# A two-layer decoder trunk with 32 experts: 32 slots per expert in four groups of TensorE, the overflow branch in mid-layer, and the next mixer's weights fetched as slots come free

## What was changed

The capacity goes from 64 to 32 slots. Gate/up and down products are cut into four column groups, each on a quarter of the width. `sel` of four experts is now 128 wide, so one gather serves four experts with 128 columns. The hidden rows come out with 128 partitions (4 quarters x 32 slots) and are turned in one transpose; `selw` is repeated four times, and the scatter runs in four row groups, one for each quarter, after each expert instead of each pair. The overflow branch is tested ahead of expert 16 rather than after the last one. The mixer weights of layer 1 are issued one by one as the slots of the last experts come free, and the down weights are laid out on the host with 16 KB in a row per partition.

```diff
-CAP = 64
+CAP = 32
+Q = P // CAP
...
-        OVER = 6
-        PAIRS_DONE = NE // 2 - 1
+        TURN_OVER = 16
+        OVER_N = TURN_OVER + LAG - 1
...
-        w_down = [A["w_expert_down"][l].rearrange("e (h p b) d -> p e h (b d)", h=2, b=2) for l in range(LAYERS)]
+        w_down = [A["w_expert_down"][l].rearrange("e p q d -> p e (q d)") for l in range(LAYERS)]
...
+                    if n == OVER_N:
+                        over(l, n, u)          # the queue's side of the branch; reloads expert n's slots after it
                 if l == 0:
-                    sp.wait_ge(ES[0]["gu_done"], NE - 2)
-                    conv_tile(0)
-                    sp.wait_ge(ES[0]["down_done"], NE - 2)
-                    conv_tile(1)
-                    sp.wait_ge(ES[0]["gu_done"], NE - 1)
-                    conv_tile(2)
...
+                    for j, (freed, count) in enumerate((("gu_done", 2), ("down_done", 2), ("gu_done", 1), ("gu_done", 1),
+                                                        ("down_done", 1), ("gu_done", 0))):
+                        sp.wait_ge(ES[0][freed], NE - count)
+                        conv_tile(j)
+                    for j in range(2):
+                        if j == 1:
+                            sp.wait_ge(ES[0]["down_done"], NE)
+                        sp.dma_start(... w_out_conv ...).then_inc(ld_mix1[6 + j], 16)
...
             def gather(S, q, j):
...
-                for k in range(nk):
+                for k in range(4):
                     for t in range(NT):
-                        last = pe.matmul(bank[bk][:, k * w:(k + 1) * w], hn_k[:, t, k0 + k, :],
-                                         sel[q % 2][:, t, e0 * CAP:e0 * CAP + w], start=(t == 0), stop=(t == NT - 1))
+                        last = pe.matmul(bank[bk][:, k * P:(k + 1) * P], hn_k[:, t, k0 + k, :], sel[q % 2][:, t, :],
+                                         start=(t == 0), stop=(t == NT - 1))
...
             gate_up:
-                    for half in range(2):
-                        last = pe.matmul(bank[0][half * CAP:(half + 1) * CAP, :], x[:, k, :],
-                                         both[:, k, :, half * 256:half * 256 + 256],
-                                         start=(k == 0), stop=(k == KD - 1))
+                    for c in range(Q):
+                        last = pe.matmul(bank[0][c * CAP:(c + 1) * CAP, 0:256], x[:, k, :],
+                                         both[:, k, :, c * P:(c + 1) * P], start=(k == 0), stop=(k == KD - 1))
...
+            def turn(S, n, b, w):
+                before(pe, S["hidT_ready"], n, 1)
+                for t in range(NT):
+                    pe.transpose(bank[1][:, (1 + t) * P:(2 + t) * P], w[:, t, :], ident)
+                pe.wait_ge(S["hid_ready"], n + 1)
+                pe.transpose(bank[1][:, 0:P], hid[b], ident).then_inc(S["turn_done"], 1)
+
+            def add_back(S, n, b, start, stop):
+                pe.wait_ge(S["y_ready"], n + 1)
+                for t in range(NT):
+                    for c in range(Q):
+                        r = slice(c * CAP, (c + 1) * CAP)
+                        last = pe.matmul(bank[4 + c][:, t * 256:(t + 1) * 256], turned[b][r, (1 + t) * P:(2 + t) * P],
+                                         rows[b][r, :], start=start and t == 0, stop=stop and t == 1)
+                last.then_inc(S["acc_done"], 1)
...
             down:
-                for c in range(4):
-                    for half in range(2):
-                        last = pe.matmul(bank[3][half * CAP:(half + 1) * CAP, :], ... 512 columns ...)
+                for f in range(4):
+                    for c in range(Q):
+                        last = pe.matmul(bank[3][c * CAP:(c + 1) * CAP, 0:256], turned[b][:, f * CAP:(f + 1) * CAP],
+                                         ring[:, d, f * D + c * 256:f * D + c * 256 + 256], start=(f == 0), stop=(f == 3))
...
             experts:
                 for n in range(NE):
+                    if n == TURN_OVER:
+                        pe.wait_ge(RS["route_ready"], l + 1)
+                        overflow(pe, before_it, body, after_it)
...
+                    gate_up(S, n, xT[q % 2][:, :, j * CAP:(j + 1) * CAP], (g, up), ld_gu[u], turns * 32, gu_half[l])
+                    if j % 2 == 0 and q + 1 < NB:
+                        gather(S, q + 1, j // 2)
+                    if j == 0:
+                        pe.wait_ge(S["selw_ready"], q + 1)
+                    turn(S, n, n % 2, selw[:, :, j * P:(j + 1) * P])
+                    if n > 0:
+                        add_back(S, n - 1, (n - 1) % 2, n == 1, False)
+                    pe.wait_ge(ld_down[u], turns * 16)
+                    down(S, n, n % 2, d)
+                add_back(S, NE - 1, (NE - 1) % 2, False, True)
```

More of the change, by code:

```diff
@@ L109, in build @@
         cv = stage[:, 1028:1540].rearrange("p (b t) -> p b t", b=2)
[L111 to L121, removed]
+        xT = [stage[:, 1024 * b:1024 * b + 1024].rearrange("p (k j) -> p k j", k=KD) for b in range(2)]
+        hid = [stage[:, 2048 + 128 * b:2176 + 128 * b] for b in range(2)]
+        turned = [stage[:, 2304 + 384 * b:2688 + 384 * b] for b in range(2)]
+        rows = [stage[:, 3072 + 256 * b:3328 + 256 * b] for b in range(2)]
+        selw = stage[:, 3584:4608].rearrange("p (t j) -> p t j", t=NT)
+        gate = stage[:, 4608:4672].rearrange("p (t e) -> p t e", t=NT)
+        rank = stage[:, 4672:4736].rearrange("p (t e) -> p t e", t=NT)
+        over_sel = stage[:, 4736:4800].rearrange("p (t j) -> p t j", t=NT)
+        over_selw = stage[:, 4800:5056].rearrange("p (t j) -> p t j", t=NT)
+        sel = [keep[:, 7168 + 256 * b:7424 + 256 * b].rearrange("p (t j) -> p t j", t=NT) for b in range(2)]
         rt = keep[:, 6144:8192]
@@ L223, in overflow @@
                         body(e * (ROUNDS - 1) + (r - 1), e, r)
+                if after_it:
+                    after_it()
         w_in0 = A["w_in_even"][0].rearrange("(p k) n -> p k n", k=KD)
@@ L302, in conv_tile, with over, body @@
                              ).then_inc(ld_mix1[j], 16)
-            for l in range(LAYERS):
[L305 to L313, removed]
+            def over(l, n, u):
+                g, up, d = slots(l, u)
+                turns = n // LAG + 1 + l * ((NE - u + LAG - 1) // LAG)
+                sp.wait_ge(RS["route_ready"], l + 1)
+                sp.wait_ge(ES[l]["down_done"], TURN_OVER)
+                def body(m, e):
+                    before(sp, OS[l]["down_done"], m, 1)
+                    load_whole(w_gate, l, e, g, [ld_over[l]] * 2)
+                    load_whole(w_up, l, e, up, [ld_over[l]] * 2)
+                    load_dn(l, e, d, ld_over[l])
+                count = sp.value_load(flag[0:1, 0:1], min_val=0, max_val=SEQ)
+                with sp.If(count > CAP):
+                    for half in range(2):
+                        sp.wait_ge(ld_gu[u][half], turns * 32)
+                    sp.wait_ge(ld_down[u], turns * 16)
+                    body(0, 0)
+                    with sp.Fori(1, NE) as e:
+                        body(e * (ROUNDS - 1), e)
+                    sp.wait_ge(OS[l]["down_done"], NE * (ROUNDS - 1))
+                    load_whole(w_gate, l, n, g, [ld_over[l]] * 2)
+                    load_whole(w_up, l, n, up, [ld_over[l]] * 2)
+                    load_dn(l, n, d, ld_over[l])
+                    sp.wait_ge(ld_over[l], (NE + 1) * 80)
+            for l in range(LAYERS):
                 for n in range(LAG):
@@ L346, in _ @@
                     load_dn(l, n, d, ld_down[u])
+                    if n == OVER_N:
+                        over(l, n, u)
                 if l == 0:
-                    sp.wait_ge(ES[0]["gu_done"], NE - 2)
-                    conv_tile(0)
-                    sp.wait_ge(ES[0]["down_done"], NE - 2)
-                    conv_tile(1)
-                    sp.wait_ge(ES[0]["gu_done"], NE - 1)
-                    conv_tile(2)
[L355 to L370, removed]
+                    for j, (freed, count) in enumerate((("gu_done", 2), ("down_done", 2), ("gu_done", 1), ("gu_done", 1),
[5 more added lines that the diff above has]
+                            sp.wait_ge(ES[0]["down_done"], NE)
+                        sp.dma_start(ring[:, 7 + j, :].rearrange("p (c n) -> p c n", c=4),
+                                     A["w_out_conv"][0].rearrange("(c p) n -> p c n", p=P)[:, 4 * j:4 * j + 4, :]
+                                     ).then_inc(ld_mix1[6 + j], 16)
             for t in range(NT):
@@ L414, in gather @@
             def gather(S, q, j):
-                bk, e0, ne, k0, nk = piece(q, j)
-                w = ne * CAP
+                bk, k0 = piece(q, j)
                 if j == 0:
@@ L449, in gate_up @@
                 last.then_inc(S["gu_done"], 1)
[L451 to L459, removed]
+            def turn(S, n, b, w):
                 before(pe, S["hidT_ready"], n, 1)
                 for t in range(NT):
```

(174 more changed lines are left out.)

57 lines of the change are left out of this document (22 added, 35 removed).

## The program it belongs to

```python
def hier_moe(h, ...):                       # 256 tokens, d = 1024
    g_prob = softmax(x2 @ w_rg + b_rg)      # 4 groups, the best one is kept
    g_w, grp = top_k(g_prob, 1)
    e_logits = (x2 @ w_re + b_re)[that group]          # 8 experts per group
    top_p, top_i = top_k(softmax(e_logits), 2)
    gate = g_w * top_p / sum(top_p)         # 256 x 2 = 512 (token, expert) pairs, 32 experts
    ...
    # per expert e, over its tokens xb (width 1024 -> 512 -> 1024):
    hb = silu(xb @ w_g[e]) * (xb @ w_u[e])
    y  = hb @ w_d[e]
    # y * gate is summed back into the rows of its tokens

def conv_mixer(h, w_in, conv_w, w_out):     # the mixer of layer 1
    b_gate, c_gate, z = split(h @ w_in, 3)
    return (b_gate * causal_conv3(c_gate * z)) @ w_out
```

## Where the time went without the edit

| | |
|---|---|
| median of 3 runs | 1296.25 us (1293.96 to 1296.92) |
| profiled execution | 1295.24 us, span 1293.3 us |
| TensorE matmul busy | 1222.1 us, 94% |
| VectorE, ScalarE busy | 277.7 us, 197.5 us |
| HBM read | 436.91 MB, mean 339 GB/s over the span |
| gate and up matmuls (L444) | 450.5 us for 2048 |
| down matmuls (L478) | 233.8 us for 1024 |
| mixer of layer 1, matmuls (L736) | 85.3 us for 384 |
| start of gate/up of two successive experts | 404.70 and 419.26 us |

### Profiler output for the unedited kernel

One profiled execution on the slowest core, in us unless ns is written; L12 is line 12 of the kernel. 1 busy time (PEld: TensorE's weight loads), 2 busy tenths in 40 slices (PEclk: granted clock), 3 DMA queues, 4 the chain that ended last, 5 costly groups with the idle time before them and its releaser, 6 DMA issues.

```text
span 1293.3 us, 12649 instructions
## 1 busy us (share of the span) xinstructions
PE 1222.1 (94%) x5338; PEld 577.4 (45%) x5338; DVE 277.7 (21%) x488; ACT 197.5 (15%) x381; POOL 69.6 (5%) x35
## 2 busy tenths in 40 slices
PE   7895999999999999999969999999999999999996
PEld 4542645434443344333328875543344343434432
DVE  7999432100110011000012223210001000100000
ACT  5211311111111111111120001111111111111110
POOL 2755000000000000000000000000000000000000
PEclk9898999999999999999988999999999999999998
DMA  9120765999999999999995425499999999999990
GB/s 352 60 104 27 316 268 209 423 421 421 422 421 420 421 421 422 422 422 421 417 336 222 194 84 241 192 422 421 422 421 421 422 420 421 421 421 421 421 404 35
DMA packets 69661, 438.87 MB, mean 339 GB/s; under 512 B 6368, under 2 KB 8416, under 8 KB 20320
## 3 DMA queue, kind: packets, MB, share of 16 engines
q1 hardware_dynamic: 69600, 437.98, 82.5%
HBM read 436.91 MB, written 1.05 MB: 339 GB/s over the span
## 4 chain that ended last, share of the span: by engine, by line
PE 85%; DVE 8%; DVEq 3%; issue 2%; ACT 1%; DMA 0%; ACTq 0%; SPq 0%
PE psum L444 34%; PE psum L478 18%; PE psum L424 9%; PE psum L468 9%; PE psum L736 7%; PE psum L702 1%; DVEq L1108 1%; DVE ring L1114 1%; PE psum L456 1%; DVEq L1105 1%; PE psum L752 1%; PE psum L746 1%; DVE ring L1106 1%; PE psum L667 1%; DVE ring L1103 1%
## 5 line engine op out<-in xcount | busy, mean ns | idle before, releaser
L444 PE MATMUL psum<-ring,stage 128*64 128x512 f32 x2048 | 450.5, 592 | 0.6 <-DVE stage L907 0.5
L444 PEld LDWEIGHTS psum<-ring,stage 128*64 128x64 f32 x2048 | 148.7, 137 | 290.4 <-issue 290.4
L478 PE MATMUL psum<-ring,stage 128*64 128x512 f32 x1024 | 233.8, 598 | 1.0 <-issue 1.0
L898 DVE TENSOR_TENSOR stage<-stage,psum 128x256 f32<-128x256 f32 x64 | 27.0, 421 | 756.8 <-ACT stage L1214 756.8
L478 PEld LDWEIGHTS psum<-ring,stage 128*64 128x64 f32 x1024 | 68.2, 136 | 156.8 <-issue 156.8
L468 PE MATMUL psum<-keep,stage 128*128 128x512 f32 x256 | 124.6, 612 | 13.8 <-issue 13.8
L424 PE MATMUL psum<-keep 128*128 128x256 f32 (+1 forms) x576 | 127.0, 367 | 2.7 <-DVE keep L883 1.9
L1235 ACT ACTIVATE keep<-psum 64x512 f32<-64x512 f32 x128 | 75.8, 592 | 308.5 <-PE psum L478 307.7
L424 PEld LDWEIGHTS psum<-keep 128*128 128x128 f32 x576 | 95.1, 190 | 57.4 <-issue 46.6
L736 PE MATMUL psum<-keep,ring 128*128 128x256 f32 x384 | 85.3, 386 | 0.8 <-DVE keep L782 0.8
L1214 ACT ACTIVATE stage<-psum 128x256 f32<-128x256 f32 x64 | 24.6, 384 | 378.4 <-PE psum L444 378.4
(11 more groups left out here) (191 smaller groups left out, 597.3 us busy)
## 6 DMA issues: line engine op xcount, KB each, us to landing
ring<-in_w_expert_gate SPq DMA_DIRECT2D x128, 1024.0 KB, 16.3
ring<-in_w_expert_up SPq DMA_DIRECT2D x128, 1024.0 KB, 17.8
ring<-in_w_expert_down SPq DMA_DIRECT2D x64, 2048.0 KB, 16.5
ring<-in_w_in_conv SPq DMA_DIRECT2D x6, 2048.0 KB, 19.4
ring<-in_w_in_even SPq DMA_DIRECT2D x2, 2048.0 KB, 12.5
ring<-in_w_out_even SPq DMA_DIRECT2D x2, 2048.0 KB, 10.8
ring<-in_w_out_conv SPq DMA_DIRECT2D x2, 2048.0 KB, 19.3
ring<-in_w_in_even SPq DMA_DIRECT2D x2, 1536.0 KB, 16.3
```

The lines of the kernel that those rows point to most:

```text
L444: last = pe.matmul(bank[0][half * CAP:(half + 1) * CAP, :], x[:, k, :], both[:, k, :, half * 256:half * 256 + 256], start=(k == 0), stop=( ...
L478: last = pe.matmul(bank[3][half * CAP:(half + 1) * CAP, :], hidT[b][:, c % 2, (c // 2) * CAP:(c // 2 + 1) * CAP], slot2(d)[:, c // 2, (c % ...
L898: dve.tensor_tensor(hid[b], hid[b], bank[0][:, 256:512], ALU.mult).then_inc(S["hid_ready"], 1)
```

## Forecast, written ahead of the run

The prediction saw DMA and TensorE tied before, and each layer bound by its weight transfer (64 x 14.9 us) after. Layer tails and starts gave 1296.3 - 25 - 24 - 6 + 2 = 1243 us, between 1228 and 1262 us.

## On the chip

The edit saved 4.4% of the run time.

The changed kernel takes 1238.06 us (median of 4 runs, 1237.77 to 1240.05) against 1296.01 us before in the same comparison: a ratio of 0.9558, 95% interval 0.9546 to 0.957. The profiled execution has a span of 1236.0 us, 57.3 us under the 1293.3 us of before.

A forecast was written before the change was run, and what follows sets the result against it.

The forecast's parts named there:

- A tie that isn't one: Both expert layers before the change: DMA at 14.9 us per expert and TensorE at 14.6 us were called equally full.
- The matrix work: Per expert on TensorE: gate and up from 6.9 to about 3.4 us, down from 3.6 to 1.8, expert some 8 us.
- The tail behind the last landing: End of each expert layer: the stretch from last weights landed to the sum shrinks, gaining 25 us in layer 0, 24 in layer 1.
- The order of work: End of layer 0: 6.7 us of branch idle was counted inside the 29 us tail, of which 25 us go.
- The start of a layer: Start of each expert layer, where transfers still pause: slots come free sooner, gaining 3 us a layer.
- The 2 us to be given back: A lower clock on a TensorE that idles, and the reordered tail, may take back 2 us.
- The other side: Expert layers: some expert has over 32 tokens, so the overflow branch runs, about 3000 us; chance of any slower result 0.08.

## Afterwards

### Why the prediction was right

**The cause.** Before, TensorE set the pace in both expert layers, at 14.6 us per expert. The transfer took slightly longer, 14.9 us for an expert's 6.29 MB at 421 GB/s, but up to three experts' weights were loaded ahead, and this lead was only used up in part: a down tile landed 11.7 us after its issue from 225 to 300 us and 26.2 us after it at the end of layer 0, where its product began 37 us after the issue. With one sixth of the expert weights left out the kernel before took 1295.8 us, ratio 1.0002: bytes didn't count. After the change they do: with the same cut the changed kernel took 1105.1 instead of 1238.1 us. The change took TensorE's chain of an expert from 14.6 to some 8 us; 5.1 us of that cut are the gate/up and down products with four column groups side by side. So a layer now ends where its transfer ends, and most of the stretch that lay behind the last landing is gone: 28.3 us became 3.7 us in layer 0. Chains of some 14 us would have done nearly as well: with the gate/up matmuls in the slower order the kernel took 1251.7 us, in one run.

**A tie that isn't one.** The prediction read from a DMA share of 1.01 and a TensorE busy for 100 of 100 us that both were full, and from the landing times that the weights were ahead at a layer's end. That was the step that mattered. Busy shares alone don't tell which gives way; the waits do. The queue that issues the loads waited for TensorE, 382 us ahead of down loads and 366 us ahead of gate/up loads; of TensorE's own waits from 225 to 1240 us none was for a load. After the change the queue waits 22 and 56 us. Before, then after (us in total, times, longest us):

```profile
SPq L295 <- PE psum L478: 382.4, 58, 9.4
SPq L288 <- PE psum L444: 365.6, 116, 23.0
...
SPq L286 <- PE psum L445: 55.5, 15, 21.4
...
SPq L293 <- PE psum L475: 21.8, 6, 4.4
```

**The matrix work: right.** Gate and up were to take 3.4 us if four column groups overlap as two did; they took 3.45 to 3.66 us where nothing was waited for, against 6.87 to 7.09 us. An expert was to take some 8 us; two successive ones took 7.4 and 8.7 us (gate/up starts at 209.47, 216.90 and 225.60 us). That it is the overlap and not the smaller matmuls is shown by the order: with the same gate/up matmuls sorted by column group, half a product took 4.57 instead of 1.93 us (a whole one 7.95 instead of 3.45 us), and with the down product's sorted 4.54 instead of 1.91 us. The Trainium skill, TensorEngine Tiling (Array Packing), section Theoretical Speedup, gives up to 4 times for a dimension of 32 or less against the full array; no run here used the full array with these matmuls, and what the runs show is another comparison, 2.3 to 2.4 times for side by side against one after the other.

**The tail behind the last landing: right.** 25 and 24 us were forecast. Layer 0 gave 24.6 us, layer 1 23.0 us: its last down tile was issued at 1236.4 us and landed 25.7 us later, 27.0 us ahead of the sum; after the change it was issued at 1195.3 us and landed 31.1 us later, 4.0 us ahead of it. How the whole gain splits into the two parts of the change: with the matrix work alone, the branch and the mixer loads in their old places, the kernel took 1250.7 us, so the shorter chain carries 45 us and the new order 12.6 us, of which 12 us lie between the last down product and the sum, where the branch had stood.

**The order of work: not weighed apart.** The prediction put the 6.7 us of branch idle into the tail without saying that moving it pays only where TensorE has slack. With the order alone changed on the kernel before, the time was 1294.8 us, ratio 1.0002. In layer 0 the end was 8.6 us shorter, but a gap in mid-layer cost 3.4 us and the product behind it 3.1 us more; in layer 1 the end was 6.9 us shorter, and the gap and the product cost 9.8 us. In the changed kernel TensorE stood 5.6 us ahead of expert 16 and 3.9 us more after its first 15 matmul instructions, while the transfer went on at 420 GB/s; the weights that had meanwhile landed let it catch up.

**The start of a layer: a little more than forecast.** 3 us a layer were put in for slots that come free sooner; counted from the first gate/up product, the last landing came 5.0 us earlier in layer 0 and 4.7 us earlier in layer 1. From 180 to 225 us the transfer moved at 287 instead of 230 GB/s, 2.6 MB more, which is 6 us at 421 GB/s.

**The 2 us to be given back: about right in size, for a mixed reason.** TensorE's clock did fall. In the changed kernel the granted clock was 0.86 from 225 to 620 us, where before it was 1.00. In half a product behind a 3 us wait it was 0.50, that is 1.2 GHz, for the first 2 us: the 32 matmul instructions took 3.2 us at a mean granted clock of 0.58, and 1.9 us at 1.00. But between experts this falls into the wait for weights; on the chain it shows once, in the last half product (2.9 instead of 1.9 us). Behind the sum another 1.4 us went, as both halves of the output are now added after the last scatter. The Trainium skill, TensorE: Matmul & The Clock Gate, section The HAM clock gate, has the engine at 1.2 GHz after it idled and at 2.4 GHz once busy; the trace agrees, with granted clocks of 0.50 and 1.00.

**The other side.** The overflow branch wasn't taken, as the time and the 436.91 MB read from HBM show, the same as before; with it each layer's weights would have been loaded again. Nothing in the profile of before could have told this, and it stays a condition of this change that depends on the data.

Together: 53 us were forecast and 58 us came. The difference is mostly the earlier landings (9.7 us in the two layers where 6 were forecast) and a mixer stage that is 1.1 us shorter.

### What to carry to other kernels

When two streams are both full, ask where each stands at the end of the stage: how long after its issue a load lands, and how long after the last landing the work ends. The second figure is the larger part of what a faster consumer can win, as the transfer is then the floor: here it was 28.3 and 27.0 us in the two layers, and 47.6 of the 58 us won came out of it. An expert's matrix work became nearly twice as fast and the kernel's time fell by 4.4%. Small side costs such as a branch should be moved into a stretch where the engine has slack; the same move on an engine that sets the pace gave nothing. And order matmuls so that neighbours lie in different column groups; how much that is worth in the total depends on the slack (here 11 to 14 us of 1238).

### What the runs showed of the hardware that was not expected

- 32 instructions of 128x32 weights and 256 columns in float32 took 4.57 us when four column groups followed each other and 1.93 us side by side, both at a granted clock of 1.00: 2.4 times, where 4 had been expected. For 64 such instructions without a wait it was 7.95 against 3.45 us.
- The instruction that issues a load took 0.33 us at the median for gate tiles before (L288), and 2.1 us, at most 8 to 10 us, after the change (L286). The queue then holds some 32 us of transfer, and the sequencer stands in the instruction itself rather than in a wait for a slot (its waits ahead of gate/up loads fell from 366 to 56 us). That is why the chain names the queue for 60% of the span, while it is the transfer that is full.
- A branch that is not taken cost TensorE a first gap of 2.6 to 6.7 us wherever its length could be read on the chain: 6.7 and 4.6 us at the ends of the two layers before, 5.3 and 2.6 us there with the matrix work alone changed, 3.4 us in mid-layer of both layers with the order alone changed. The granted clock was lower after it (0.70 over the next product in mid-layer of layer 0). In three places a second gap followed a few matmuls later: 1.4 us at the end of layer 1 with the matrix work alone changed, 2.6 us in layer 1 with the order alone changed, 3.9 us in layer 0 of the changed kernel. The profile names nothing that ended these gaps, so their cause stays open.
- The transfer held 421 to 423 GB/s for 400 us on end. The Trainium skill, DMA: Bandwidth & Descriptors, section Specifications, puts the fabric's ceiling at 435 GB/s; the trace is at 97% of it.
